# Group 1's v tiles ahead of its keys, the halo's projection behind them, and query tile 0 last, in a two-layer streaming encoder

### What is the reference?

```python
n = rms_norm(h, g_mix[0])
qkv = n @ w_qkv                       # 16 query heads, 4 key and 4 value heads of 64
q = rms_norm(q, q_g); k = rms_norm(k, k_g)
# a query chunk of 64 reads its own and the two chunks before it
s = einsum('bnqkgd,bnskd->bnkgqs', q, k) * HEAD_DIM ** -0.5 - slopes * dist
probs = exp(s - m) / (sum(exp(s - m)) + exp(sink - m))
y = einsum('bnkgqs,bnskd->bnqkgd', probs, v) @ w_o
```

### What was edited?

In `qkv_bundles`, for every group but 0, the four v tiles come first, then the two k jobs, then q, with head norms one job behind. This touches group 1 of both stages; the small groups have their own order. In stage 0 group 0's jobs carry nothing of the halo. The halo's norm and its k and v are put into group 1's list behind the four v tiles, and the first attention list runs over the tiles 1, 2, 3, 0. The budget of group 1's list is 98000 instead of 92000 in stage 0. The halo's norm is made in two squares of four chunks each by POOL and eight sums in one step, in bank 3 instead of 5. The last job on the block wkv is then a k job in stage 0, so the trigger of a weight load names it too. The wait for the bias table stands at the first score tile, whichever it is.

```diff
 def by_chunk(ph, gi):
-    return ph in ("gn", "n0", "nh")
+    return ph in ("gn", "n0")
...
     lag = 2 if gi == 0 else 1
-    for c in [("kp", st, gi, p) for p in range(2)]:
-        out.append(([c + (0,), c + (1,)], 8 * n))
-        wait.append(("hb",) + c)
+    heads = [("qp", st, gi, c) for c in range(8)]
+    if gi == 0:
+        for c in [("kp", st, gi, p) for p in range(2)]:
+            out.append(([c + (0,), c + (1,)], 8 * n))
+            wait.append(("hb",) + c)
+    else:
+        heads = [("kp", st, gi, p) for p in range(2)] + heads
     for t in tiles_of(*groups_of(st)[gi]):
         out.append(([("vp", st, gi, t)] + wait[:1], 8 * 256))
         wait = wait[1:]
-    for q in [("qp", st, gi, c) for c in range(8)]:
+    for q in heads:
...
 def pooled_norm(st, ph, gi):
+    if ph == "nh":
+        return [[("psq", st, ph, gi, 0)], [("psq", st, ph, gi, 4)]] + norm_tail(st, ph, gi)
...
-        out += flat(threaded(qkv_bundles(0, 0, 512), doubled(pooled_norm(0, "nh", "h")), 9))
-        out += flat(qkv_bundles(0, "h", 128, halo=True))
+        out += flat(qkv_bundles(0, 0, 512))
         rest = [(slot, 1600) for slot in pooled_norm(0, "n0", 1)]
...
-    rest += qkv_bundles(st, 1, 512)
-    out += merged((attn_bundles(st, range(0, 4)), 58000), (rest, 74000 if st else 92000))
+    later = qkv_bundles(st, 1, 512)
+    if st == 0:
+        halo = [(slot, 600) for slot in pooled_norm(0, "nh", "h")] + qkv_bundles(0, "h", 128, halo=True)
+        later = later[:4] + halo + later[4:]
+    rest += later
+    out += merged((attn_bundles(st, range(0, 4) if st else (1, 2, 3, 0)), 58000), (rest, 74000 if st else 98000))
...
-            bank = 5 if s[2] == "nh" else 3 if s[2] == "fn0" else 3 + s[3]
+            bank = 3 if s[2] in ("nh", "fn0") else 3 + s[3]
...
+                if ph == "nh":
+                    for c in range(8):
+                        i = PSQ["psq", st, ph, gi, c // 4 * 4]
+                        pe.wait_ge(psqs, i)
+                        ins = pe.matmul(pb[b][:, 0:n], ones_d[:], tph[(i - 1) % 2][:, c % 4 * 128:(c % 4 + 1) * 128], start=(c == 0), stop=(c == 7))
+                    ins.then_inc(stat, 1)
+                    continue
...
-                else:
-                    pool.wait_ge(xl[gi][c], xcount(st, gi))
+                    x = hTh[:, c:c + 4, :]
+                    pool.tensor_tensor(tph[(i - 1) % 2].rearrange("p (c q) -> p c q", c=4), x, x, ALU.mult).then_inc(psqs, 1)
+                    continue
+                pool.wait_ge(xl[gi][c], xcount(st, gi))
...
-            job = s[:4] if s[0] in ("qp", "wo") and s[4] else s
+            job = s[:4] if s[0] in ("kp", "qp", "wo") and s[4] else s
```

More of the change, by code:

```diff
@@ L478, in tabulate @@
             PSQ.mark(s)
-            PRING[PSQ.n] = ("nm",) + s[1:]
+            PRING[PSQ.n] = ("nm",) + (s[1:4] if s[2] == "nh" else s[1:])
         elif k == "cp":
@@ L903, in pe_program @@
                 _, _, t, g, half = s
-                if st == 0 and t == 0:
-                    if first("bias"):
-                        pe.wait_ge(bl, 16)
+                if first("bias"):
+                    pe.wait_ge(bl, 16)
                 if first(("kv", st)):
```

### What did one profiled run look like?

How to read it: one execution, slowest core, us unless ns; L and a number is a source line. 1 busy time by engine, 2 the same in 40 slices (tenths; PEclk the granted TensorE clock), 3 DMA queues, 4 the chain that set the end, 5 groups by cost and what they waited for, 6 DMA issues and landing times.

```text
span 2080.9 us, 34455 instructions; the slowest of 8 cores (2079.0 to 2081.3 us)
## 1 busy us (share of the span) xinstructions
PE 1967.4 (95%) x11764; PEld 1010.4 (49%) x11764; DVE 858.9 (41%) x1744; ACT 749.0 (36%) x1501; POOL 257.8 (12%) x329
## 2 busy tenths in 40 slices
PE   6799999989999999998788999998899999999998
PEld 2454444435554444443355555554565555555554
DVE  2344431374563133217444343226646641343236
ACT  5475320263432333004566533105534322432014
POOL 2112001200001200121301200111000002100110
PEclk9799999999999999999889999999999999999999
DMA  8623333334434544337423333331454325433312
GB/s 183 114 50 62 71 72 71 66 56 77 76 63 71 100 74 82 71 61 210 94 31 70 62 61 68 65 57 31 90 90 92 62 50 93 79 64 62 63 30 92
DMA packets 39231, 157.84 MB, mean 76 GB/s; under 512 B 6280, under 2 KB 10888, under 8 KB 28552
## 3 DMA queue, kind: packets, MB, share of 16 engines
q0 software_dynamic: 22784, 129.05, 35.3%
q1 hardware_dynamic: 16280, 26.60, 4.3%
HBM read 273.66 MB, written 11.80 MB: 137 GB/s over the span
## 4 chain that ended last, share of the span: by engine, by line
PE 85%; DVE 6%; ACT 4%; issue 4%; POOL 0%; DMA 0%; DVEq 0%; ACTq 0%; SPq 0%; POOLq 0%
PE pb L1001 22%; PE pb L1011 22%; PE pb L1065 8%; PE pb L1035 8%; PE pb L1043 8%; PE pb L885 4%; PE pb L1027 3%; DVE nT L1253 3%; PE pb L991 2%; PE pb L913 1%; PE pb L921 1%; PE pb L1054 1%; DVE ad L1343 1%; PE pb L865 1%; PE pb L900 1%
## 5 line engine op out<-in xcount | busy, mean ns | idle before, releaser
L1001 PE MATMUL pb<-nT,wr 128*128 128x512 bf16 (+1 forms) x2560 | 471.9, 347 | 0.0
L1011 PE MATMUL pb<-arena,wr 128*128 128x512 bf16 (+1 forms) x2560 | 471.9, 347 | 0.0
L1011 PEld LDWEIGHTS pb<-arena,wr 128*128 128x128 bf16 x2560 | 229.1, 98 | 241.6
L1001 PEld LDWEIGHTS pb<-nT,wr 128*128 128x128 bf16 x2560 | 229.1, 98 | 241.2
L1324 DVE TENSOR_TENSOR arena<-ad 128x512 bf16<-128x512 f32 x320 | 191.6, 615 | 283.6 <-ACT ad L1197 283.5
L1197 ACT ACTIVATE ad<-pb 128x512 f32<-128x512 f32 x320 | 163.7, 532 | 299.2 <-PE pb L1001 298.3
L1081 ACT ACTIVATE sq<-hT 128x512 bf16<-128x512 f32 (+1 forms) x188 | 105.5, 561 | 372.4 <-DVE hT L1335 349.7
L1043 PE MATMUL pb<-nT,wr 128*128 128x512 bf16 (+1 forms) x960 | 191.9, 347 | 0.0
L1333 DVE TENSOR_TENSOR tp<-pb,rstd 128x512 f32<-128x512 f32 (+1 forms) x80 | 48.9, 611 | 339.9 <-PE pb L1011 339.5
L1035 PE MATMUL pb<-wr,nT 128*128 128x384 bf16 x1088 | 182.8, 330 | 4.9 <-DVE nT L1253 4.8
L1065 PE MATMUL pb<-arena,wr 128*128 128x512 bf16 (+1 forms) x960 | 177.1, 347 | 2.1 <-DVE tp L1380 2.1
(11 more groups left out here) (128 smaller groups left out, 1736.2 us busy)
## 6 DMA issues: line engine op xcount, KB each, us to landing
wr<-w POOLq DMA_DIRECT2D x64, 1024.0 KB, 9.4
wr<-w_v POOLq DMA_DIRECT2D x16, 768.0 KB, 9.0
wr<-w_u POOLq DMA_DIRECT2D x16, 768.0 KB, 7.7
wr<-w_x POOLq DMA_DIRECT2D x16, 768.0 KB, 7.6
hT<-xT SPq DMA_DIRECT2D x32, 256.0 KB, 5.9
wr<-w_g POOLq DMA_DIRECT2D x8, 1024.0 KB, 9.2
yT<-hT SPq DMA_DIRECT2D x32, 256.0 KB, 2.6
wr<-w_q POOLq DMA_DIRECT2D x4, 1024.0 KB, 14.0
```

Source lines behind the costliest of these rows:

```text
L1001: ins = pe.matmul(out[:, 0:n], w[:, kc, f % 4 * 128:(f % 4 + 1) * 128], nT[:, kc, t0:t0 + n], start=(kc == 0), stop=(kc == 7))
L1011: ins = pe.matmul(out[:, 0:n], w[:, f, :], hid[:, f, t0:t0 + n], start=(f == 0), stop=(f == 31))
```

### How fast was the old version?

| | |
|---|---|
| device time, median of 3 runs | 2083.89 us (2083.82 to 2085.65) |
| span of the profiled execution, slowest core | 2081.3 us (cores 2079.0 to 2081.3) |
| device time less that span | 2.6 us |
| TensorE busy | 1967.4 us, 95% of the span |
| DVE, ACT, POOL busy | 858.9, 749.0, 257.8 us |
| first attention stage with group 1's projections | 48 to 128 us |
| the same in stage 1 | 1022 to 1090 us |

### What happened to the run time?

New time over old: 0.9917, so faster.

The changed kernel takes 2069.68 us (median) where the kernel before takes 2085.65 on the same chip: ratio 0.9917, 95% interval 0.9901 to 0.9932. Forecast were 2066.4 with a range of 2058 to 2073. The time lies 3.3 us above the forecast, 1.9 by the median of the three, and inside the range. The profiled execution's slowest core is again core 7, so its rows stand beside those of before without a correction.

The account below looks back on a forecast made before the run. TensorE, busy nearly throughout, was taken as the bound, so only its waits and low clock could give time back. Gains of 9.0 us in stage 0 and 8.5 in stage 1 took 2083.89 to 2066.4, range 2058 to 2073.

Parts of the forecast that it names:

- (e): Whole kernel, the author's own forecast: waits gone and one or two low-clock stretches, 2066.4 us; chance 0.54.
- Waits on the k eviction gone: Group 1, both stages: v5 and v6 no longer wait for k's banks, and no such waits at q1 or k1.
- Stage 1: Group 1's new order from first projection to q0: 9.0 us less, taken as 8.5, bounds 6 and 9.5.
- (c): Bank waits move to q0 and q1, or k1, and each stage loses its 9 us: 2084 or 2075; chance 0.06.
- Part 1: Stage 0 up to v4's end: first score at 49.6, group 1's logarithm at 58.3, v4 done at 66.4; -11.5 us.
- Port: Stage 0, POOL's halo squares under group 1's DVE applications: costs 0 to 2.1 us, taken as 1.0.
- (b): Stage 0, port lock in full, each halo square holding up an application: 1.1 us more, 2067.5; chance 0.2.
- Part 2: Stage 0, v4's end to q7's end: 39.0 us against 40.7, including a new 2.4 us halo wait; -1.7.
- Clock: Stage 0: half-clock stretches of 4 us behind two waits, 1.9 each, plus 0.5 for the slow beginning: 4.3 lost.
- (a): No clock loss and no port loss: 23.3 us gained, 2060.6; chance 0.17.
- (d): Stage 0, clock stays low from v4 through q7, doubling 36.6 us of work: slower, 2097.7; chance 0.03.
- Tail: Stage 0, from q7 to the first output projection: 8.2 us instead of 9.3, two pv normalisations instead of three; -1.1.

Follow-up runs that it names:

- e2_halo_move: The changed kernel with keys again ahead of v in group 1, leaving the halo's move alone: 2085.88 us, 1.0001 of the kernel before.
- e3_squares_late: The changed kernel with POOL's two halo squares waiting for the last of group 1's eight applications on DVE: 2068.22 us, 0.9912 of before.
- e1_v_first: The kernel before with only group 1's v tiles ahead of its keys, and the weight-load trigger that follows: 0.9918 of before when timed again.

### Why the prediction held, and where it didn't

Direction, range and size held; the time is that of the likeliest case (e), waits gone and low stretches present. That the ratio stands for 17.3 us where 17.5 were forecast is in part luck, as core 7's rows, from which the sum was made, show 14.1. Two terms of the absolute time were off as well: its start, 2083.89, was a median of three and is 2085.65 over five, and the 2.6 us between span and device time, taken as constant, are 1.0 to 1.1 in every execution of this result. Step by step:

- **Waits on the k eviction gone, none at q1 or k1.** Right in both stages. The opposite case, rival (c), fell; e2_halo_move shows the waits return with the old order.
- **Stage 1, -9.0 taken as -8.5.** Right: -8.45 on core 7 (21.65 to 13.2), 8.6 by the medians of the cores.
- **Part 1, first score and logarithm.** Mis-sized. The last head sum was to come 0.4 earlier for eight sums less; on core 7 it stands at 49.92, 0.1 later, and such a gain is below the shift of that sum between cores. The logarithm is at 59.17, not 58.3: -10.6 instead of -11.45.
- **Port, 1.0 of a range of 0 to 2.1.** Mis-sized: 1.8, shown by e3_squares_late. v4 ends at 69.1. Forecast were 66.4 at full clock, 67.9 with the 1.0 and the 0.5 for the slow beginning, so 1.2 of the miss arises up to here: 0.85 by the logarithm and 0.8 by the port, less the 0.5 for the slow beginning, which cost nothing, as DVE set v4's pace. Rival (b) had the port right, and its 2067.5 is nearer to the measured time.
- **Part 2, 39.0 at full clock.** Right: 43.25 from v4's end to q7's (112.35), less the 3.9 lost to the clock, are 39.35. The halo wait was forecast at 2.4 and is 2.4.
- **Clock, two stretches of 4 us behind two waits.** The loss is right at 3.9 against 3.8; the picture is half right. The first stretch lasts 10.2 us in all but begins ahead of v4's end, where the engine waits for DVE anyway, so only 4.4 of it cost. Rivals (a) and (d) fell.
- **Tail 8.2.** It is 8.7.

The misses of stage 0, 1.2+0.45+0.5, make the 9.0 into 6.85. On the span of 2081.3, -14.1 instead of -17.5: 2.15 from these, 1.2 from the two places that were not followed.

The step that failed is not in the sum but in what it was put down to: **Part 1's -11.5**, from the halo's move, was the largest term of stage 0, and Part 2's -1.7 seemed to show the rest. In the comparison with before this adds up, since both parts changed at once. With each part taken alone the picture is another: v's order gives the whole gain, 0.9918, and the move 1.0001. In Part 2 the v order's gain (the waits and the clock behind them) had already paid for the halo's work, the attention moved behind the first projection, the new wait and the low clock. Costed against e1_v_first, the move has 10.6 us of such terms against its head start of 10.2, which leaves nothing. That costing was made only after the runs; the one made ahead of e2_halo_move, for the move with the old order, still gave it 2 to 3.5 us.

### What carries over to other kernels?

Cost each part of a change against a kernel that has the others: work moved behind a milestone makes that milestone earlier and gives nothing if the next one still has to wait for it. Order the consumers of a small ring of PSUM banks so that the slow evictions fall where no job asks for their bank next; that alone was worth 0.8% here. Where TensorE must be paced by another engine, keep that engine's port free, and weigh matmuls that do nothing against the clock that the idle time costs.

### What was not expected of the hardware?

- While TensorE's matmuls waited for DVE one by one (1.46 and 1.86 us busy in two windows of 4), the clock went to its low level for 10.2 us, in both stages (63.3 to 73.5, 1019.0 to 1029.3). With unused matmuls between them it stayed at 1.00 in stage 1, and in stage 0 it held until 70.0 and was low for 3.4 us. The busy time of such windows does not settle it alone: the kernel before kept 1.00 with 1.83 us busy while k0 was paced.

```profile
74.00:78.00 4.00, 1.83 (x9) 0.60 (x9) 3.32 (x7) 0.00 (x0) 0.00 (x0) 1.00 1.05 166
```

- Two POOL squares of 128x512 from SBUF beside four two-input DVE operations cost DVE 1.80 us and POOL 0.48, nearly the squares' whole time.
- Where group 0's last head sum stands varies by up to 5 us between cores of one execution (1.6 in that of before), so that absolute times of different executions can't be compared at the level of 1 us.
